# Prompt attention: the second head's probabilities scaled on GpSimd

**Trace summary.** One profiled execution on the slowest core, in us unless ns is written; L12 is line 12 of the kernel. 1 busy time (PEld: TensorE's weight loads), 2 busy tenths in 40 slices (PEclk: granted clock), 3 DMA queues, 4 the chain that ended last, 5 costly groups with the idle time before them and its releaser, 6 DMA issues.

```text
span 2985.4 us, 52385 instructions
## 1 busy us (share of the span) xinstructions
PE 2834.4 (95%) x21215; PEld 2621.1 (88%) x21215; DVE 1372.7 (46%) x1999; ACT 760.8 (25%) x1164; POOL 205.5 (7%) x298
## 2 busy tenths in 40 slices
PE   7999999999999899999999999999978867999999
PEld 7999998787878699999988999999955546999999
DVE  4433443536363644244532442444568844543442
ACT  3211223222222222122314221223235522221221
POOL 0000003122121000000001000000010032000000
PEclk9999999999999999999999999999979989999999
DMA  3222223333342322222326222222140064222222
GB/s 107 84 90 73 89 79 113 108 132 129 107 150 90 126 78 88 74 85 93 121 94 215 58 89 80 78 94 77 57 156 1 1 196 137 80 82 92 77 83 90
DMA packets 83119, 287.58 MB, mean 96 GB/s; under 512 B 10464, under 2 KB 18720, under 8 KB 82352
## 3 DMA queue, kind: packets, MB, share of 16 engines
q1 hardware_dynamic: 64224, 212.37, 22.5%
q0 software_dynamic: 18768, 73.42, 7.1%
HBM read 260.97 MB, written 33.16 MB: 99 GB/s over the span
## 4 chain that ended last, share of the span: by engine, by line
PE 86%; DVE 6%; issue 2%; DMA 2%; ACT 1%; POOL 1%; POOLq 1%; ACTq 0%; DVEq 0%
PE ps L413 71%; PE ps L658 4%; PE ps L1283 2%; DVE att_stats L1772 1%; PE ps L1260 1%; DVE probs L1784 1%; PE ps L1674 1%; PE ps L709 1%; DVE probs_T L1794 1%; DMA sample_state<-in_state 1%; DMA out_state_s<-sample_state 1%; PE ps L701 1%; PE ps L1137 1%; PE ps L682 1%; PE ps L1130 0%
## 5 line engine op out<-in xcount | busy, mean ns | idle before, releaser
L307 DVE TENSOR_TENSOR w_low<-w_staged,w_high 128x1024 fp32r<-128x1024 f32 (+1 forms) x334 | 443.4, 1328 | 533.9 <-ACT w_high L302 524.4
L302 ACT ACTIVATE w_high<-w_staged 128x1024 fp32r<-128x1024 f32 (+1 forms) x334 | 372.4, 1116 | 1096.0 <-PE ps L413 966.8
L413 PE MATMUL ps<-xh_a,w_high 128*128 128x288 f32 x1920 | 412.0, 296 | 11.5 <-ACT ret_v L809 7.5
L413 PE MATMUL ps<-xh_b,w_high 128*128 128x288 f32 x1792 | 393.1, 301 | 25.0 <-DVE xl_b L372 12.7
L413 PE MATMUL ps<-xl_a,w_high 128*128 128x288 f32 x1920 | 409.9, 294 | 0.0
L413 PE MATMUL ps<-xh_a,w_low 128*128 128x288 f32 x1920 | 407.5, 293 | 0.0
L413 PE MATMUL ps<-xl_b,w_high 128*128 128x288 f32 x1792 | 388.6, 298 | 0.0
L413 PE MATMUL ps<-xh_b,w_low 128*128 128x288 f32 x1792 | 388.3, 298 | 0.0
L413 PEld LDWEIGHTS ps<-xh_a,w_high 128*128 128x128 f32 x1920 | 305.7, 187 | 16.8 <-issue 15.0
L413 PEld LDWEIGHTS ps<-xh_b,w_high 128*128 128x128 f32 x1792 | 291.4, 191 | 27.5 <-issue 16.7
L413 PEld LDWEIGHTS ps<-xh_a,w_low 128*128 128x128 f32 x1920 | 307.0, 188 | 0.0
(11 more groups left out here) (355 smaller groups left out, 3122.6 us busy)
## 6 DMA issues: line engine op xcount, KB each, us to landing
w_staged<-in_wa SPq DMA_DIRECT2D x270, 512.0 KB, 3.6
w_staged<-in_wb SPq DMA_DIRECT2D x64, 704.0 KB, 4.1
sample_state<-in_state POOLq DMA_DIRECT2D x32, 512.0 KB, 7.2
out_state_s<-sample_state POOLq DMA_DIRECT2D x32, 512.0 KB, 4.3
cmp_pages<-in_pages_cmp POOLq DMA_DIRECT2D x20, 256.0 KB, 4.8
kv_raw<-in_pages_cmp POOLq DMA_DIRECT2D x16, 256.0 KB, 4.5
kv_raw<-in_pages_cmp SPq DMA_DIRECT2D x16, 256.0 KB, 4.3
k_pages<-in_pages_k SPq DMA_DIRECT2D x32, 128.0 KB, 3.3
```

Source lines behind the costliest of these rows:

```text
L302: act.activation(wh[:, slot, 0:size], wf[:, slot, 0:size], ACT.Copy).then_inc(hi_ready, 1)
L307: dve.tensor_tensor(wl[:, slot, 0:size], wf[:, slot, 0:size], wh[:, slot, 0:size].bitcast(F32), ALU.subtract).then_inc(lo_ready, 1)
L413: mm = pe.matmul(ps[:, out + h, 0:HALF], w[:, slot, cols:cols + P], m[:, h * HALF:(h + 1) * HALF], start=(first and n == 0), stop=(last an ...
```

**Old kernel.**

| what | value |
| --- | --- |
| median of three executions | 2986.47 us |
| the profiled execution, its own time | 2987.05 us |
| its span in the profile | 2985.4 us |
| TensorE matmul busy | 2834.4 us (95%) |
| VectorE busy | 1372.7 us (46%) |
| ScalarE busy | 760.8 us (25%) |
| GpSimd busy | 205.5 us (7%) |
| granted TensorE clock, whole span | 0.981 |
| turning in the prompt attention (L1674), first to last start | 2210.0 to 2389.3 us |
| idle time before TensorE's turning, ended by the scaling (L1784) | 22.0 us |

**Reference program.**

```python
s_s = jnp.einsum('bqghd,bgqskd->bqghsk', qg, k_s) * scale
p_s = jax.nn.softmax(jnp.where(valid_k, s_s, NEG), axis=-1)
o_s = jnp.einsum('bqghn,bgqnd->bqghd', p_s, v_s)
s_w = jnp.einsum('bqghd,bkgd->bqghk', qg, k_w) * scale
p_w = jax.nn.softmax(jnp.where(valid_w, s_w, NEG), axis=-1)
o_w = jnp.einsum('bqghk,bkgd->bqghd', p_w, v_w)
o = g[..., 0:1] * o_c + g[..., 1:2] * o_s + g[..., 2:3] * o_w
```

**Modification.** The multiplication by gate over sum is divided. VectorE scales the first head's rows, GpSimd the second head's. Both start when the factors are written (new semaphore a_ls), and the turning waits for both (a_p from VectorE, new a_pg from GpSimd). GpSimd gets a loop of 64 scalings after the transfers that it starts at the beginning of the attention.

```diff
--- before.py
+++ after.py
@@ -1631,6 +1631,7 @@
         a_s, a_mx, a_exp, a_p, a_t, a_ptv, a_pta, a_v, a_high, a_o = (sem(f"att_{n}") for n in (
             "scores_done", "max_ready", "exp_done", "probs_ready", "probs_turned", "turned_taken_v",
             "turned_taken_a", "o_done", "o_high", "o_split"))
+        a_ls, a_pg = sem("att_factors_ready"), sem("att_probs_ready_by_pool")
         N_ATT = 8 * KT
 
         def flat(t):
@@ -1667,6 +1668,7 @@
             def turned(n):
                 t, i, j = part(n)
                 pe.wait_ge(a_p, n + 1)
+                pe.wait_ge(a_pg, n + 1)
                 past(pe, a_ptv, n)
                 past(pe, a_pta, n)
                 for g in range(2):
@@ -1778,14 +1780,10 @@
                 dve.wait_ge(a_exp, n + 1)
                 cv.link(dve.reciprocal(ls[:, n % 2, :], sums[:, n % 4, :]))
                 gate = gt[:, i, 6 * t + 1 + j:6 * t + 5 + j:3]
-                cv.link(dve.tensor_tensor(ls[:, n % 2, :], ls[:, n % 2, :], gate, ALU.mult))
-                for g in range(2):
-                    row = pr[:, j, g, 0:P * (i + 1)]
-                    ins = dve.tensor_scalar(row, row, ls[:, n % 2, g:g + 1], None, ALU.mult)
-                    if g == 0:
-                        cv.step(ins)
-                    else:
-                        ins.then_inc(a_p, 1)
+                dve.tensor_tensor(ls[:, n % 2, :], ls[:, n % 2, :], gate, ALU.mult).then_inc(a_ls, 1)
+                dve.wait_ge(a_ls, n + 1)
+                row = pr[:, j, 0, 0:P * (i + 1)]
+                dve.tensor_scalar(row, row, ls[:, n % 2, 0:1], None, ALU.mult).then_inc(a_p, 1)
 
             def taken(n):
                 t, i, j = part(n)
@@ -1848,6 +1846,11 @@
             for n in ("win_k", "win_v"):
                 pool.dma_start(o[n], a[n]).then_inc(win_sent, 16)
             values_pool(pool, 0, 0)
+            for n in range(N_ATT):
+                t, i, j = part(n)
+                pool.wait_ge(a_ls, n + 1)
+                row = pr[:, j, 1, 0:P * (i + 1)]
+                pool.tensor_scalar(row, row, ls[:, n % 2, 1:2], None, ALU.mult).then_inc(a_pg, 1)
             pool.wait_ge(a_v, N_ATT)
 
 
```

**Outcome.** New time over old: 1.0121, so slower.

The changed kernel takes 3020.54 us, the median of four executions (3017.58 to 3021.83), against 2985.54 us for the kernel before in the same comparison: a ratio of 1.0121, 95% interval 1.0097 to 1.0145. That is 35 us more.

The account below looks back on a forecast made before the run. The prediction took the attention's loop of VectorE scaling and TensorE turning, about 190 of 2986 us, as the bound; +0.33 us per 512-key part gave +5 over 16 parts, rounded up to 2992 us, range 2978 to 3012.

Parts of the forecast that it names:

- The step that failed: GpSimd's scaling in prompt attention: priced from copies (211 ns at 32 elements, 297 at 128), 0.9 ns an element, 641 ns at 512.
- Behind one another: 512-key parts: GpSimd's scaling charged behind VectorE's, 0.48 + 0.64 + about 0.15 of handing over = 1.27 us, 0.33 more.
- The sum: Prompt attention: +5 us over the 16 parts of 512 keys, nothing elsewhere; 2986 + 5, rounded up to 2992 us.
- the short parts: Short parts of the prompt attention: no time added, because TensorE has other work there.
- 0.3 us of VectorE's freed time: 384-key parts: VectorE itself is late there, so 0.3 us freed on it about meets the same delay.
- The rival: GpSimd's scaling at its two-source rate, 1.26 us for 512, adds 27 us in all: 3013 us; slower had chance 0.30.

**Why the prediction missed.**

The prediction was 2992 us (2978 to 3012), no change within 0.5%; the kernel took 3020.5, 1.2% more than before.

The attention runs as 64 parts, eight for each pair of heads: two each of 128, 256, 384 and 512 keys. In each, the rows of both heads are scaled, and then TensorE turns (transposes) them.

**The main cause.** Every part's turning now needs GpSimd's half of the scaling, which in the parts of 256 keys and more comes last. GpSimd's scaling of a row by a column takes 695 ns at 128 keys, 1082 at 256, 1469 at 384 and 1855 at 512, while VectorE does the same work in 287 to 487 ns. At 512 keys the time from the start of the scaling to the start of the turning went from 0.94 to 2.01 us, and each such part got 1.05 us longer. With GpSimd only passing on the message and VectorE scaling both heads, the kernel took 2982.8 us (ratio 0.9992, 0.9978 to 1.0005); with GpSimd copying the same rows instead of scaling them, 2981.7. So neither the hand-over nor the traffic but this operation costs the time.

**The step that failed.** The prediction took GpSimd's price from its copies, 211 ns at 32 elements and 297 at 128, and carried the line of 0.9 ns an element over to the scaling: 641 ns at 512 keys. For a copy that line was right: a copy of 512 keys in this very place took 616 ns. For a multiplication by a column it was not. At 512 keys the measured 1855 ns are 616 ns of a copy, 949 ns more for the form (1565 ns when VectorE was not running beside it), and 290 ns of being held by VectorE. Whether the multiplication or the column operand costs the 949 ns is open; no run separates them. The Trainium skill (GPSIMD Engine Reference, 4.1 Engine selection) says of elementwise operations with one input that GpSimd is "roughly line-rate". Against VectorE's scaling, 0.52 ns for each further element, the copies at 0.83 fit that roughly; the scaling at 2.5, if its column does not count as a second input, does not, and the measurement decides.

**Behind one another.** The prediction charged GpSimd's work behind VectorE's, as if the two could not run together. The runs bear out a part of that. Beside VectorE, GpSimd's scaling took 90 ns longer at 128 keys and 290 at 512 than after it; and beside GpSimd's copy, VectorE's scaling took 922 ns and not 487. The two hold each other up, each by the other's duration less about 0.2 us and not for the whole of it: with the copy both were done after 0.92 us, where one behind the other they would take 1.10. When GpSimd was made to start only after VectorE's scaling, the kernel took 3030.35 us. The Trainium skill (SBUF — State Buffer, Who interferes with whom) says that of a VectorE operation on two ports and a GpSimd operation, whichever issues first blocks the other for its whole instruction. By the recorded starts this case does not agree: the time added is less than the whole instruction, and VectorE started first both with the scaling and with the copy on GpSimd, by 0.06 and by 0.03 us, and was the one to go on in the first and the one to wait in the second; the measurement decides. Which ports VectorE's scaling used no run shows.

**The sum.** The prediction had +0.33 us for each part of 512 keys, nothing for the others and +5 us in all. Measured were +1.05 us at 512 keys, and at a full clock +1.1 at 512, +0.23 and +0.57 at 384, +0.36 at 256, and nothing at 128. The prediction put the short parts at nothing because TensorE has other work there; that held at 128 keys and not at 256. At 384 keys it set 0.3 us of VectorE's freed time against the delay, and the parts did get longer by about 0.3 us less than the wait: from the start of the scaling to the turning it was 1.07 and 0.80 us in the two parts and is 1.63 in both now, 0.56 and 0.83 more. That this 0.3 us is VectorE's freed time no run shows by itself. Eight parts took 26.50 us at a full clock, and 22.81 in the kernel before; over eight pairs of heads that makes 29.5 us.

**A term that was missing.** The rest, 0.80 us a pair of heads or 6.4 us in all, is TensorE's clock by this estimate. In the changed kernel it falls to half for about 3.4 us in each pair of heads, after TensorE was idle for 1.25 us; in the kernel before it does not fall in these parts. With extra work on TensorE in that wait, the parts of 256 keys went from 3.09 and 3.54 to 2.68 us, but the clock fell elsewhere and the kernel still took 3021.4 us. That a fallen clock costs time is seen in one trace: with GpSimd starting after VectorE, eight parts took 27.43 us at a full clock and 30.08 at 0.89. That the 6 us would come back with the clock was seen only in stretches, not in a kernel's time.

**The rival.** The prediction's way to slower, GpSimd at its two-source rate (2.5 ns an element with the fixed part spread over 576 elements), had the mechanism right and came to 3013 us; slower had a chance of 0.30. Its +27 us is near the 29.5 measured at a full clock, in part by luck: it had GpSimd's operation too short (1.26 us at 512 keys, where 1565 ns were measured without VectorE beside it) and charged the whole of it behind VectorE's, where the two overlapped (1.74 us by its sum, 1855 ns measured for the two). Most of what it fell short by is the clock's 6.4 us. What spoke for it was in the trace before: every arithmetic operation on GpSimd there cost 1405 ns or more for 576 elements, and only copies and clearings were cheap. An arithmetic operation should have been priced by the arithmetic rows.

**What to carry to other kernels.**

Price an operation on GpSimd by a row of the same form, not by a copy of the same size: here the scaling by a column took 2.5 times as long as a copy at 512 elements, even alone. When two engines share one step that a third waits for, the step lasts as long as the slower one, so work handed to an engine that is several times slower is not to be halved; the half by heads left 1855 ns beside 487. And ask for the best case first: with almost nothing on GpSimd, the kernel gained only 0.5% (ratio 0.995, 0.9931 to 0.9968), which is about what such a division could have brought at best (even the one column ended 0.15 us after VectorE's scaling of 512 keys).

**What the runs showed of the hardware.**

- GpSimd's multiplication of fp32 rows by a column in place took 605, 925, 1246 and 1565 ns for 128, 256, 384 and 512 elements with VectorE's scaling out of the way. A copy, which was not the one held up, took 296, 403, 509 and 616.
- VectorE's and GpSimd's operations held each other up, and which one waited depended on the form: GpSimd's scaling waited (695 to 1855 ns beside VectorE, 605 to 1565 after it), but beside GpSimd's copy VectorE's scaling waited (401 to 922 ns and not 287 to 487). The time added was the other operation's duration less about 0.2 us at every size.
- Even a single column on GpSimd ended only 0.15 us after VectorE's scaling of 512 keys, 0.58 us after its own start.
- TensorE's granted clock fell to 0.50 for about 3.4 us after an idle time of 1.25 us at 256 keys, but not after one of 1.60 us at 512 keys; with the first filled with work it fell elsewhere (after 1.65 us at 512 keys in some pairs of heads). In the runs with a copy, one column or no work on GpSimd it stayed at 1.00 from the second pair of heads on.
